# Stick-breaking attention on one core: score banks and the order of scores, transposes, copies and sigmoids

## What was changed

A tile of up to 512 keys (k mod 8 below 4) gets one PSUM bank of its own, bank k mod 8; the four wider tiles keep a pair of banks each, in turn. `SCORE_BACK` says how many tiles back the scan must be done before a tile's scores are written. On TensorE, within a step, the earlier pair's first `values` group now comes before the first `to_keys`, and two `to_keys` groups come before the second tile's scores. On ScalarE, `keep_tile` of the first tile follows its `break_tile` directly, the first two copies come after it, and `out_hi` comes ahead of the second tile's sigmoids.

```diff
+SCORE_BACK = (2, 3, 3, 4, 3, 2, 2, 2)
...
-        z_ps = [psum[:, 2 * b:2 * b + 2, :].rearrange("p a n -> p (a n)") for b in range(2)]
+        z_wide = [psum[:, 2 * b:2 * b + 2, :].rearrange("p a n -> p (a n)") for b in range(2)]
+
+        def z_of(k):
+
+            j = k % NT
+            return psum[:, j, :] if j < 4 else z_wide[j % 2]
...
-                wait(pe, stick_done, i * (2 * NT) + (k - 1))
+                wait(pe, stick_done, i * (2 * NT) + (k + 1 - SCORE_BACK[k % NT]))
...
-                    if more:
-                        scores(i, 2 * n + 4)
-
                     here = pair(n) + 1
                     before = 0 if first and n == 0 else pair(n - 1) + 1
-                    for g in range(max(here, before)):
-                        if g < here:
-                            to_keys(i, n, g)
+
+                    def prior(g):
                         if g < before:
                             if n:
                                 values(i, n - 1, g)
                             else:
                                 values(i - 1, 2 * QP - 1, g)
-                        if more and g == 0:
-                            scores(i, 2 * n + 5)
+
+                    if more:
+                        scores(i, 2 * n + 4)
+                    prior(0)
+                    for g in range(min(2, here)):
+                        to_keys(i, n, g)
+                    if more:
+                        scores(i, 2 * n + 5)
+                    for g in range(1, 4):
+                        prior(g)
+                        if 2 <= g + 1 < here:
+                            to_keys(i, n, g + 1)
...
-                    for g in range(4):
-                        if not (last and n >= 2 * QP - 2):
-                            (break_tile if g % 2 == 0 else keep_tile)(i, 2 * n + 4 + g // 2)
-                        if g <= pair(n):
-                            keys_in(i, n, g)
+                    more = not (last and n >= 2 * QP - 2)
+                    here = pair(n) + 1
+                    if more:
+                        break_tile(i, 2 * n + 4)
+                        keep_tile(i, 2 * n + 4)
+                    for g in range(min(2, here)):
+                        keys_in(i, n, g)
                     if out:
                         out_hi(*out)
+                    if more:
+                        break_tile(i, 2 * n + 5)
+                    if here > 2:
+                        keys_in(i, n, 2)
+                    if more:
+                        keep_tile(i, 2 * n + 5)
+                    if here > 3:
+                        keys_in(i, n, 3)
```

More of the change, by code:

```diff
@@ L1227, in scores @@
             def scores(i, k):
-                hb, _, zb, tb = tile_of(k)
+                hb, _, _, tb = tile_of(k)
+                z = z_of(k)
                 if tb == 0:
                     pe.wait_ge(qk_in[hb], (i + k // (2 * NT)) * (6 * 16) + 6 * 16)
-                wait(pe, stick_done, i * (2 * NT) + (k - 1))
+                wait(pe, stick_done, i * (2 * NT) + (k + 1 - SCORE_BACK[k % NT]))
                 s = (tb + 1) * P
@@ L1237, in scores @@
                     for n in range(2):
-                        mm = pe.matmul(z_ps[zb][:, c0:c1], q_st[hb][:, tb * P:(tb + 1) * P], k_st[hb][n][:, c0:c1],
+                        mm = pe.matmul(z[:, c0:c1], q_st[hb][:, tb * P:(tb + 1) * P], k_st[hb][n][:, c0:c1],
                                        start=(n == 0), stop=(n == 1 and c1 < s))
-                mm = pe.matmul(z_ps[zb][:, s - P:s], ident_bf[:], mask_bf[:], start=False, stop=True)
+                mm = pe.matmul(z[:, s - P:s], ident_bf[:], mask_bf[:], start=False, stop=True)
                 mm.then_inc(z_done, 1)
@@ L1645, in break_tile @@
                 wait(act, aT_psum, i * (2 * GH) + groups_before(k // 2 - QP + 1))
-                act.activation(brk[m][e][:, (1 - e) * P:(2 * m + 2) * P], z_ps[e][:, 0:(tb + 1) * P],
+                act.activation(brk[m][e][:, (1 - e) * P:(2 * m + 2) * P], z_of(k)[:, 0:(tb + 1) * P],
                                ACT.Sigmoid, scale=SCALE).then_inc(brk_done, 1)
@@ L1651, in keep_tile @@
                 act.wait_ge(brk_done, i * (2 * NT) + (k + 1))
-                act.activation(z_ps[e][:, 0:(tb + 1) * P], z_ps[e][:, 0:(tb + 1) * P],
+                act.activation(z_of(k)[:, 0:(tb + 1) * P], z_of(k)[:, 0:(tb + 1) * P],
                                ACT.Sigmoid, scale=-SCALE).then_inc(keep_done, 1)
@@ L2128, in sticks @@
                 unused = brk[m][e][:, (1 - e) * P:(2 * m + 2) * P]
-                keep = z_ps[e][:, 0:(tb + 1) * P][:, ::-1]
+                keep = z_of(k)[:, 0:(tb + 1) * P][:, ::-1]
                 dve.tensor_tensor_scan(row, keep, unused, 1.0, ALU.mult, ALU.bypass).then_inc(stick_done, 1)
```

## The program it belongs to

```python
for blk in range(s // Q_BLOCK):                 # 8 blocks of 128 queries
    q0 = blk * Q_BLOCK
    kv_len = q0 + Q_BLOCK
    z = jnp.einsum('bthd,bshd->bhts', q[:, q0:kv_len], k[:, :kv_len]) * scale
    causal = s_pos < t_pos
    log_keep = jnp.where(causal, jax.nn.log_sigmoid(-z), 0.0)
    survive = lax.cumsum(log_keep, axis=3, reverse=True) - log_keep
    a = jnp.where(causal, jnp.exp(jax.nn.log_sigmoid(z) + survive), 0.0)
    outs.append(jnp.einsum('bhts,bshd->bthd', a, v[:, :kv_len]))
```

## The kernel as it stood

| | before |
|---|---|
| time, median of 3 runs | 2692.06 us (2689.78 to 2693.9) |
| the profiled execution's own time | 2693.77 us |
| its span, granted TensorE clock | 2692.1 us, 0.98 of full speed |
| busy: PE, DVE, ACT, POOL | 2541.5, 1483.2, 1028.1, 1110.5 us |
| PE, scores (L1238, costliest group) | 112.3 us busy, 50.7 us idle before them |
| PE, values (L1268) | 165.2 us |
| DVE, scans (L2130) | 173.4 us |
| POOL, products (L910) | 153.1 us |

### Profiler output for the unedited kernel

The page is one execution under the profiler, slowest core; times in us unless marked ns, Lnnn a source line. Parts: engine busy times, 40 slices in busy tenths (PEclk is TensorE's granted clock), DMA queues, the critical chain, the costliest instruction groups (busy, mean ns, idle before and its releaser), DMA issues.

```text
span 2692.1 us, 35493 instructions
## 1 busy us (share of the span) xinstructions
PE 2541.5 (94%) x13100; PEld 2150.4 (80%) x13100; DVE 1483.2 (55%) x1959; ACT 1028.1 (38%) x1507; POOL 1110.5 (41%) x716
## 2 busy tenths in 40 slices
PE   7998999998999999998999978888997999999997
PEld 7997888876888887887998857676796888888886
DVE  3214655658655587776311135555338655588775
ACT  5222212135444433334211157677425444433332
POOL 2221221236555556555222144444235555556554
PEclk9999999999999999998999989999999999999998
DMA  5222112132544564443333544333122544564443
GB/s 165 94 89 98 63 50 76 62 117 82 171 154 151 174 215 171 141 172 125 110 110 140 171 118 110 94 94 94 56 62 97 170 149 153 186 218 157 142 168 119
DMA packets 180418, 342.56 MB, mean 127 GB/s; under 512 B 12225, under 2 KB 95169, under 8 KB 178241
## 3 DMA queue, kind: packets, MB, share of 16 engines
q1 hardware_dynamic: 173632, 311.47, 35.5%
q10 hardware_dynamic: 6656, 29.36, 2.7%
HBM read 235.95 MB, written 104.86 MB: 127 GB/s over the span
## 4 chain that ended last, share of the span: by engine, by line
PE 77%; DVE 9%; ACT 4%; issue 4%; DMA 3%; POOL 2%; SPq 0%; ACTq 0%; DVEq 0%; POOLq 0%
PE psum L1133 22%; PE psum L1179 16%; PE psum L950 13%; PE psum L937 12%; PE psum L961 5%; PE psum L1268 3%; DVE stick L2130 2%; PE psum L1255 2%; PE psum L1238 2%; ACT psum L1652 1%; PE psum L1054 1%; DMA a_raw<-a_forms 1%; DVE ra_lo L2010 1%; ACT brk L1646 1%; POOL rw_lo L891 1%
## 5 line engine op out<-in xcount | busy, mean ns | idle before, releaser
L1179 PE MATMUL psum<-rw_hi,ra_hi 128*128 128x512 f32 x896 | 352.9, 394 | 18.7 <-DVE acc L2028 15.2
L1179 PE MATMUL psum<-rw_lo,ra_hi 128*128 128x512 f32 x896 | 351.3, 392 | 0.0
L1179 PE MATMUL psum<-rw_hi,ra_lo 128*128 128x512 f32 x896 | 351.2, 392 | 0.0
L804 POOL TENSOR_TENSOR w_lo<-stage,w_hi 128x1024 fp32r<-128x1024 f32 x56 | 134.2, 2418 | 507.3 <-ACT w_hi L1325 507.3
L891 POOL TENSOR_TENSOR rw_lo<-blk,rw_hi 128x512 fp32r<-128x512 f32 x152 | 235.6, 1580 | 180.1 <-ACT rw_hi L1475 180.1
L2130 DVE TENSOR_TENSOR_SCAN stick<-psum,brk 128x128 f32<-128x128 f32 (+7 forms) x128 | 173.4, 1356 | 167.8 <-ACT psum L1652 166.3
L910 POOL TENSOR_TENSOR brk<-brk,stick 128x128 f32<-128x128 f32 (+7 forms) x128 | 153.1, 1205 | 229.3 <-DVE stick L2130 215.8
L2010 DVE TENSOR_TENSOR ra_lo<-a_raw,ra_hi 128x512 fp32r<-128x512 f32 x224 | 228.5, 1029 | 21.8 <-ACT ra_hi L1464 21.6
L1464 ACT ACTIVATE ra_hi<-a_raw 128x2048 fp32r<-128x2048 f32 x56 | 107.4, 1917 | 339.0 <-PE psum L1179 216.6
L950 PE MATMUL psum<-w_hi,hT_hi 128*128 128x256 f32 x768 | 219.8, 286 | 1.4 <-DVE hT_lo L2137 1.4
L950 PE MATMUL psum<-w_lo,hT_hi 128*128 128x256 f32 x768 | 218.6, 285 | 0.0
(11 more groups left out here) (229 smaller groups left out, 6404.4 us busy)
## 6 DMA issues: line engine op xcount, KB each, us to landing
a_raw<-a_forms SPq DMA_DIRECT2D x56, 1024.0 KB, 5.3
a_forms<-a_out SPq DMA_DIRECT2D x64, 512.0 KB, 3.1
blk<-mlp_w_in SPq DMA_DIRECT2D x28, 1024.0 KB, 5.4
a_forms<-a_out SPq DMA_DIRECT2D x32, 768.0 KB, 3.3
stage<-a_w_in_in SPq DMA_DIRECT2D x16, 1024.0 KB, 5.4
stage<-mlp_w_in SPq DMA_DIRECT2D x16, 1024.0 KB, 6.0
raw<-mlp_w_in SPq DMA_DIRECT2D x32, 512.0 KB, 5.5
x_res<-xt SPq DMA_DIRECT2D x24, 512.0 KB, 4.9
```

Of the source, the lines that this page charges most:

```text
L804: pool.tensor_tensor(w[b][1][:, c], raw[:, c], w[b][0][:, c].bitcast(F32), ALU.subtract).then_inc(unit_ready, 1)
L1179: mm = pe.matmul(psum[:, down_bank(n, tp), :], ring_a[n % 3][sa][:, k, tp * P:(tp + 1) * P], ring_w[n % 3][sw][:, k, :], start=(p in (1, 2 ...
```

## Measured

The kernel now needs 1.5% less time.

| | before | after |
|---|---|---|
| time, median of 4 runs | 2691.31 us (2689.78 to 2693.9) | 2650.55 us (2647.66 to 2653.65) |
| the profiled execution's own time, its span | 2693.77, 2692.1 us | 2653.23, 2651.5 us |
| granted TensorE clock, mean of the span | 0.98 | 0.982 |
| busy: PE, DVE, ACT, POOL | 2541.5, 1483.2, 1028.1, 1110.5 us | 2534.1, 1482.2, 1031.4, 1107.4 us |

The ratio after to before is 0.9848, 95% interval 0.9831 to 0.9865: faster by 1.5%, or 40.8 us. TensorE's idle time (span less busy time) falls from 150.6 to 117.4 us, and its busy time falls by 7.4 us; the other engines are busy for about as long as before.

What follows compares the result with a forecast made beforehand. TensorE was taken to have the most work in the attention, idling mainly while scores waited for scans to free PSUM banks. Winning 1.5 us per head net, 24 us over 16 heads, gave 2692 - 24 = 2668 us, range 2646 to 2690.

Steps and rivals of the forecast that it cites:

- The scores' wait is the idle time that can be won: TensorE in the attention: scores waiting for scans to return PSUM banks cost 2.5 us per head, some 40 us over 16.
- TensorE's own work of 18.7 us a head stays: Attention heads: about 18.7 us of each head is TensorE's own work, which the change does not lessen.
- a head of 21.4 us: Attention timeline: a head takes 1728.68 - 1707.30 = 21.4 us, so 300 us hold 14 heads.
- The 256-key tile's wait of 1.63 us goes: With single banks its scores need only the 640-key tile's scan, not the 768-key tile's, so 1.63 us per head goes.
- what is given back: Part of the 1.63 us moves to later transposes, leaving 1.5 us per head net, 24 us over 16 heads.
- the sum: 1.5 us per head net, 24 us over 16 heads: 2692 - 24 = 2668 us.
- Part of the wait moves to the transposes of the 640- and 768-key tiles: After the 256-key scores, TensorE's transposes wait for GpSimd's products, started at 1717.29; other scores and values fill only part.
- The other waits stay: The 128-key tile still waits 0.61 us; wide tiles still share two bank pairs, their waits at most a little shorter.
- ScalarE's copies behind whole pairs of sigmoids could hold the transposes up: Strongest opposite case: transposes wait for their two banks, 0.5 us per head more than won, 2700 us; slower chance 0.13.

## Review

### Why the forecast direction held and its size fell short

The main cause: TensorE was the engine with the most work in the attention but stood idle because scores could not start until a scan had given their PSUM banks back. This wait fell from 29.6 to 5.9 us in a stretch of 260 us, a head went from 22.1 to 19.2 us in the mean, and the kernel from 2691.31 to 2650.55 us (ratio 0.9848, interval 0.9831 to 0.9865). About half of the gain comes from the banks and half from the two orders: the banks with the old orders took 2668.36 us, the orders with the old banks 2668.93 us. A smaller part, some 6 us between the two profiled executions, is clock: in four of twelve heads before the change TensorE ran at the lower granted clock for a while, and in none after it.

- *The scores' wait is the idle time that can be won, about 40 us over 16 heads, and TensorE's own work of 18.7 us a head stays.* Right for the heads at the full clock: TensorE was busy for 18.6 and 18.9 us of them in turn, and is now busy for 18.7 us in the mean of twelve. What it left out is the clock. It took a head of 21.4 us for all of them, though the windows that it read had clocks of 0.95 and 0.98: four of twelve heads took 23.07 to 23.33 us, with TensorE busy for 20.4 to 20.6 us. So the gain of 40.8 us is not this wait alone: the wait fell from 2.5 to 0.4 us a head, an estimate of 33 us over 16 heads from the two stretches, and the clock's 6 us come on top. The Trainium skill, in "Perfetto Trace Analysis", section "Optimization Strategy", says that a gap repeating on the engine that should be saturated can mean that there is too little SBUF or PSUM for the next tile. This case agrees for PSUM: the 256-key tile's scores stood for 1.62 to 1.81 us in each of twelve heads, and with the single banks, the old orders, and an older scan to wait for given to that one tile alone, the kernel took 2666.79 us against 2688.42.
- *The 256-key tile's wait of 1.63 us goes, which with what is given back is worth 24 us.* Right for the wait, and nearly so for the banks by themselves: they gave 22.9 us, and the shorter wait of that tile alone gave 21.6 us (2688.42 - 2666.79). That 24 and 22.9 lie so close is partly luck: the heads at the full clock became shorter by 1.2 us (21.5 to 20.3), 20 us over 16 heads and not 24, and the rest fits the falls of the clock, which were not in the sum.
- *Part of the wait moves to the transposes of the 640- and 768-key tiles.* Right for the banks alone, where TensorE waited 9.1 us before transposes in 260 us, against 2.2 before the change (one wait of 2.2 us at the start of the stretch is in both). But the sum gave back only 0.13 us a head for it (1.63 less 1.5), and the other 6.9 us are some 0.5 us a head. Wrong for the whole change: 0.3 us. In the new order a `values` group and a second group of transposes stand between the scores, so the products are done by the time they are wanted: with TensorE's new order this wait is 0.3 us with either order on ScalarE, and with ScalarE's new order but TensorE's old one it is 14.6 us.
- *The other waits stay, at most a little shorter because the second sigmoid no longer stands behind a copy.* This step failed. The sum priced the two orders at next to nothing, and by themselves they gave 22.3 us, as much as the banks. The forecast looked at ScalarE's order only. With the banks and ScalarE's new order but TensorE's old one the kernel took 2676.93 us, more than the banks alone, as transposes waited 14.6 us for products. With TensorE's new order and ScalarE's old one it took 2674.3 us, as the second sigmoid waited behind a copy that itself waited for the later transposes. With the banks, only both orders together shorten the waits for scans and for transposes: what the banks alone leave, 11.6 us before scores and 9.1 us before transposes in 260 us, becomes 5.9 and 0.3 us. In the whole change the 768-key tile's scan starts 7.5 to 7.8 us after the head's first scan, where it was 8.1 to 8.2 before, and with ScalarE's order and the banks but TensorE's old order 8.9 to 9.1.
- *ScalarE's copies behind whole pairs of sigmoids could hold the transposes up, 2700 us.* Did not happen: in 260 us of the kernel after, no wait of the transposes for a copy is listed.

So the forecast of 2668 us was the banks' share alone, 17 us above the measured 2650.55 us.

### What to carry to other kernels

Where the busiest engine waits for a buffer, follow each wait to the tile that holds the buffer: here one tile of eight, held up by the scan of another tile that only shared its banks, carried about half of the gain. Price an order of work on two engines as one change: each order alone, on top of the banks, cost 6 to 9 us, and together they gained 18. Set the sum against the idle time of the busiest engine in its stage (38.5 us in 300, so some 44 in 16 heads of 21.4 us, an estimate), and read several heads before taking one for all: a lower granted clock in some of them, here 1.4 to 1.7 us each, can go or stay with the change.

### What the runs showed of the hardware that was not expected

The granted clock of the kernel before fell to its lower level inside four heads of the twelve from 1640.98 to 1905.74 us, each time just after the 256-key tile's scores had stood for 1.80 to 1.81 us. In two heads with a wait of 1.80 us, in one with 1.74 and in the five with 1.62 to 1.63 us it did not fall. In the traces of the other seven kernels, where no wait from 1620 to 1860 us is that long before these scores, it does not fall in that stretch. That the wait brings the fall is likely by this, but no run tests it by itself.

Summed busy times of groups of matmuls are not TensorE's time. The transposes' group takes 89.1 us with the banks alone and 80.4 in the whole change for the same 576 instructions, as more of them stand seven or eight in a row rather than three or four, yet TensorE is busy for 18.7 us of a head in both: neighbours overlap, and their ends are modelled in the profile. The 93.3 us of the kernel before hold some of its time at the lower clock. The groups of the kernel before, of the banks alone and of the whole change, as line, operation, count, busy us, mean ns and idle before:

```profile
L1255 PE MATMUL psum<-ident,brk 128*128 128x128 f32 x576 | 93.3, 287 | 6.0 <-POOL brk L910 6.0
```

```profile
L1266 PE MATMUL psum<-ident,brk 128*128 128x128 f32 x576 | 89.1, 277 | 13.1 <-POOL brk L920 9.1 <-ACT aT L1671 4.0
```

```profile
L1266 PE MATMUL psum<-ident,brk 128*128 128x128 f32 x576 | 80.4, 277 | 1.2 <-POOL brk L920 0.7 <-ACT aT L1677 0.6
```
